# VectorE's low halves one step after ScalarE's high halves, and loads handed out one per step, in a hybrid decoder layer

## The chip, the core and the metric

The kernel runs on one core of a Trainium2 chip. Its engines work side by side, each through its own list of instructions in order: TensorE (PE in the rows; PEld is its loading of weights), VectorE (DVE), ScalarE (ACT), GpSimd (POOL) and SyncE (SP), which here issues most of the transfers. They wait for each other by semaphores. The metric is the device time of one execution in microseconds (us), the median of the runs.

## What is computed

One decoder layer over 2048 prompt tokens and 8 sequences of 4 sample tokens (2080 tokens of width 1024). The part that the change touches is the feed-forward block at the end (width 3072):

```python
h = rmsnorm(x, p['g_ffn'])
uf = h @ p['w_ffn_gate']
uf_ext = jnp.concatenate([ffn_hist.astype(x.dtype), uf], axis=1)
uc = causal_dwconv(uf_ext, p['conv_f_w'], p['conv_f_b'])
x = x + (jax.nn.gelu(uc) * (h @ p['w_ffn_up'])) @ p['w_ffn_down']
```

All is float32. Ahead of this block come the input projection, a recurrent and an attention branch, and the output projection, which the change leaves alone.

## The kernel before

**Products.** A float32 product is made of three passes: each operand is split into a high part (a rounded copy, by ScalarE) and a low part (the operand less its high part, by VectorE), and TensorE adds hi·hi, lo·hi and hi·lo. Weights are split into `w_hi` and `w_lo`, the moving operands into `b_hi` and `b_lo`.

**Gate and up.** The tokens are taken in three pairs of two halves of 348 columns (`PAIRS`). For each of 24 tiles of the width 3072 (`FT`) there is a macro, i = 0 to 71 over all pairs; a macro has seven products, k = 0 to 6, each of 12 matmuls. The seven come from a fast scheme (seven block products in place of eight) and use seven moving operands, named B11, B21, B22 and T1 to T4; the T's are sums of blocks. This text writes i.k for step k of macro i, so 47.6 is the last step of macro 47. Products k = 2 and 5 belong to the macro before.

**The operands of the next pair.** At the end of a pair (macros 23 and 24, and 47 and 48) the seven operands are split anew: the table `HANDOVER` says at which step each slot has become free. There ScalarE copies the high part (line 1204, 128x1392) and VectorE subtracts (line 1878, `split_moving`), both at the same step: VectorE waits for `mh_ready` before the subtraction. TensorE waits for `ml_ready` where it first uses the operand, five or six steps later. For the first pair the first four are made before gate and up begin, the other three in macro 0 (`FIRST`). At the end of macro 71 the first two operands of the down product are split in the same way (`DOWN_BEGINS`, `split_group`, lines 1361 and 2059).

**What hangs on what in a step.** ScalarE splits the weight seven products ahead, VectorE six ahead, so VectorE's subtraction needs what ScalarE made a step earlier. Besides, in macro i, ScalarE copies product sums out of PSUM (`p1s` at k = 1, `p5s` at 4, `u2s` at 5), applies the first tap of the convolution (line 1290, at k = 2 from `gx`, at 6 for the macro before) and the gelu; VectorE adds `gx` at k = 2 (line 2003) and k = 6 (line 2019), the other taps at k = 3 and 0 (line 1983), the gated products (`uca`, `ucb`, lines 2046 and 2052) and `upb` at k = 0 (line 2012). TensorE may not begin product i.2 before `upb` of the macro before has freed its bank, nor i.6 before `u2s` of macro i is copied.

**Transfers.** SyncE goes through a loop over the macros: stores of finished rows, loads of weights for the macros ahead (`stage`, and the stored weight sums `s_sum`), and the preparation of sums of down weights (`d_raw`, loaded in one macro of three, stored in another). At the end of macro 56 it loads six blocks of gated rows for the down product (`load_part`, line 532, 696 KB each), at the end of macro 64 six blocks of the residual (`load_res`, line 535), each six in a row.

Of the kernel before, what the change touches and what calls it, by code (L numbers as in the profile page):

```python
# [36 lines left out]
FT = FF // P  # L37
# [5 lines left out]
CHUNKS = 5  # L43
# [27 lines left out]
PAIRS = len(PAIR_AT)  # L71
MACROS = PAIRS * FT
# [45 lines left out]
DOWN_BEGINS = {4: 0, 5: 1}  # L118
# [49 lines left out]
def build(nc, a, o):  # L168
    with ExitStack() as ctx:
# [335 lines left out]
        def b_split(p, j):  # L505
            return KD * CHUNKS + 7 * p + (B11, B21, T1, T2, T3, T4, B22).index(j) + 1
# [16 lines left out]
        def ff_complete(e, macros):  # L523
            for u in range(2):
                e.wait_ge(ffa_stored[u], X0 + 16 * (macros // 2))
                e.wait_ge(ffb_stored[u], X0 + 16 * (macros // 2))
# [7 lines left out]
        def load_res(e, p, n):  # L534
            e.dma_start(res[p % 2][n][:], a["x1"][:, n, PAIR_AT[p]:PAIR_AT[p] + 2 * HALF]).then_inc(low_loaded if n >= KN else top_loaded, 16)
# [59 lines left out]
        def _(e):  # L595
# [220 lines left out]
            for i in range(MACROS):  # L816
                load_s(i + 1, 2)
                load_gate(i + 2)
                store_s(i, 3)
                store_s(i + 1, 0)  # L820
                if 0 <= i - 2:
                    store_b(i - 2)
                store_s(i + 1, 1)
                if 0 <= i - 1:
                    store_a(i - 1)
                load_up(i + 2)
                store_s(i + 1, 2)
                load_s(i + 2, 0)
                load_s(i + 2, 1)
                load_s(i + 1, 3)  # L830
                if d_unit(i, 0) is not None:
                    load_d(d_unit(i, 0))
                if d_unit(i, 2) is not None:
                    store_d(d_unit(i, 2))
                if i == 2 * FT + 8:
                    e.wait_ge(ml_ready, b_split(PAIRS - 1, B22))
                    e.wait_ge(summed_t, 4 * PAIRS)
                    ff_complete(e, FT)
                    for j in range(2):
                        for g in range(KQ):  # L840
                            load_part(e, 0, j, g)
                if i == 2 * FT + 16:
                    e.wait_ge(d_stored, D0 + 64 * D_UNITS)
                    for half_ in range(2):
                        e.wait_ge(x1_stored[half_], 16 * CHUNKS)
                    for n in range(6):
                        load_res(e, 0, n)

            def store_y(p, h, k):
                last = p == PAIRS - 1 and h == 0  # L850
# [636 lines left out]
        def _(e):  # L1487
# [654 lines left out]
            for i in range(MACROS + 1):  # L2142
                for k in range(7):
                    if has_product(i, k):
                        ahead_of = number_of(i, k) + LO_AHEAD
                        if ahead_of < PRODUCTS:
                            split_weight(ahead_of)
                        else:
                            split_down(ahead_of - PRODUCTS)
                    if k == 1 and i < FT:  # L2150
                        sum_s(i, 3)
                    if k == 1 and i + 1 < FT:
                        sum_s(i + 1, 0)
                    if k == 2 and i + 1 < FT:
                        sum_s(i + 1, 1)
                    if k == 4 and i + 1 < FT:
                        sum_s(i + 1, 2)
                    if k == 0 and 0 <= i - 1 < MACROS:
                        c22(i - 1)
                    if k == 0 and 0 <= i - 2:  # L2160
                        taps_second(i - 2)
                    if k == 2 and i < MACROS:
                        c11(i)
                    if k == 2 and 0 <= i - 2:
                        ff_second(i - 2)
                    if k == 3 and 0 <= i - 1 < MACROS:
                        ff_first(i - 1)
                    if k == 3 and i < MACROS:
                        taps_first(i)
                    if k == 6 and 0 <= i - 1 < MACROS - 1:  # L2170
                        c12(i - 1)
                    for r, at, j in ((1, 4, 0), (1, 6, 1), (2, 2, 2), (2, 4, 3)):
                        if k == at and d_unit(i, r) is not None:
                            sum_d(d_unit(i, r), j)
                    if (i, k) == (0, 0):
                        sum_t(0, 3)
                    if handover(i, k):
                        split_moving(*handover(i, k))
                    if k == 5 and i % FT in (12, 14, 16, 18) and i < 2 * FT:
                        sum_t(i // FT + 1, i % FT // 2 - 6)  # L2180
                    if (i, k) == (1, 4):
                        rstd_of(CHUNKS - 1)
                    if 2 <= i < 6 and k in (4, 5):
                        normed(CHUNKS - 1, 2 * (i - 2) + k - 4)
                    if i == MACROS - 1 and k in DOWN_BEGINS:
                        split_group(DOWN_BEGINS[k])

            for t in range(HALVES + 18):
                if t == 0:
# [692 lines left out]
```

## Time and profile before

| | us |
|---|---|
| median of 3 runs | 2669.14 |
| lowest and highest run | 2665.87, 2674.26 |
| the profiled execution, its own time | 2666.6 |
| its span, first to last instruction | 2664.9 |

Some 1.7 us of the profiled execution lie around its span. In a row of the timeline the columns are start, duration, engine, line, operation, what it writes and reads, the shape and a count; behind it in brackets the idle time of the engine ahead of it and whose work ended that. A matmul's record is about twice as long as the distance to the next start, since matmuls are pipelined.

### The profile page before, as it was taken

What the parts mean: (1) busy time and instruction counts of PE and PEld (TensorE: products, weight loads), DVE (VectorE), ACT (ScalarE), POOL (GpSimd) and SP (SyncE); (2) the same over time, 40 slices, a digit from 0 to 9 for tenths busy, and PEclk for the clock granted to TensorE, in tenths of its full rate; (3) what the DMA queues carried; (4) which work ended last, traced back from release to release, by engine and by line L of the source; (5) the groups of instructions that cost most, each with busy time, mean ns of one, the idle gap of its engine ahead of it and who ended that gap; (6) DMA issues with size and microseconds to landing.
All of it is one profiled execution on the core that took longest, in us unless ns stands there. A gap on an engine that the chain in (4) does not pass through costs nothing.

```text
span 2664.9 us, 45502 instructions
## 1 busy us (share of the span) xinstructions
PE 2549.9 (96%) x15730; PEld 2482.7 (93%) x15730; DVE 2149.9 (81%) x3921; ACT 1579.8 (59%) x3067; POOL 480.5 (18%) x619
## 2 busy tenths in 40 slices
PE   8999999978799999989999999999999999999997
PEld 7899999967688989989999999999999999999997
DVE  7999999768876776799888877878777667897877
ACT  6776677667567754455555655556555555555553
POOL 1333433467611430000000000000000000000000
PEclk9999999979899999999999999999999999999999
DMA  5344344466575438865755567675686565858642
GB/s 182 114 168 167 124 166 140 143 198 217 186 261 168 127 113 294 322 213 189 243 186 184 175 215 255 212 228 191 220 270 199 191 224 182 270 174 274 218 139 94
DMA packets 268559, 521.89 MB, mean 196 GB/s; under 512 B 30532, under 2 KB 125636, under 8 KB 264244
## 3 DMA queue, kind: packets, MB, share of 16 engines
q1 hardware_dynamic: 205584, 429.41, 49.5%
q10 hardware_dynamic: 58932, 72.60, 8.3%
q0 software_dynamic: 3824, 17.07, 1.6%
q8 instruction: 123, 2.02, 0.3%
q14 instruction: 96, 0.79, 0.1%
HBM read 404.07 MB, written 114.92 MB: 195 GB/s over the span
## 4 chain that ended last, share of the span: by engine, by line
PE 74%; DVE 14%; issue 4%; DMA 4%; ACT 3%; POOL 1%; SPq 0%; ACTq 0%; DVEq 0%; POOLq 0%
PE bank L2706 11%; PE bank L2707 11%; PE bank L2708 11%; PE bank L2745 6%; PE bank L2746 6%; PE bank L2747 6%; PE bank L2511 4%; PE bank L2433 4%; PE bank L2435 3%; PE bank L2434 3%; PE bank L2540 2%; DVE w_lo L1497 2%; PE bank L2523 2%; PE bank L2539 1%; DVE d L1660 1%
## 5 line engine op out<-in xcount | busy, mean ns | idle before, releaser
L2706 PE MATMUL bank<-b_hi,w_hi 128*128 128x348 f32 x2016 | 651.8, 323 | 22.1 <-DVE upb L2012 10.5
L2708 PE MATMUL bank<-b_hi,w_lo 128*128 128x348 f32 x2016 | 649.9, 322 | 0.0
L2707 PE MATMUL bank<-b_lo,w_hi 128*128 128x348 f32 x2016 | 649.4, 322 | 0.0
L2706 PEld LDWEIGHTS bank<-b_hi,w_hi 128*128 128x128 f32 x2016 | 380.5, 189 | 26.1 <-DVE w_lo L1912 12.1
L2707 PEld LDWEIGHTS bank<-b_lo,w_hi 128*128 128x128 f32 x2016 | 380.1, 189 | 0.0
L2708 PEld LDWEIGHTS bank<-b_hi,w_lo 128*128 128x128 f32 x2016 | 380.0, 188 | 0.0
L2745 PE MATMUL bank<-b_hi,w_hi 128*128 128x348 f32 x1008 | 325.8, 323 | 0.0
L2746 PE MATMUL bank<-b_lo,w_hi 128*128 128x348 f32 x1008 | 323.9, 321 | 0.0
L2747 PE MATMUL bank<-b_hi,w_lo 128*128 128x348 f32 x1008 | 323.3, 321 | 0.0
L2433 PE MATMUL bank<-h_hi,w_hi 128*128 128x416 f32 x800 | 286.7, 358 | 18.9 <-DVE h_lo L1510 18.9
L2435 PE MATMUL bank<-h_hi,w_lo 128*128 128x416 f32 x800 | 284.1, 355 | 0.0
L2434 PE MATMUL bank<-h_lo,w_hi 128*128 128x416 f32 x800 | 281.4, 352 | 0.0
L1367 ACT ACTIVATE w_hi<-stage 128x512 fp32r<-128x512 f32 x252 | 158.8, 632 | 192.8 <-PE bank L2747 187.4
L1912 DVE TENSOR_TENSOR w_lo<-s_sum,w_hi 128x512 fp32r<-128x512 f32 x288 | 198.2, 691 | 85.0 <-ACT w_hi L1244 77.0
L1244 ACT ACTIVATE w_hi<-s_sum 128x512 fp32r<-128x512 f32 x288 | 180.7, 628 | 73.8 <-PE bank L2708 61.4
L1497 DVE TENSOR_TENSOR w_lo<-stage,w_hi 128x1024 fp32r<-128x1024 f32 x140 | 192.2, 1373 | 35.5 <-ACT w_hi L884 35.0
L2087 DVE TENSOR_TENSOR w_lo<-stage,w_hi 128x512 fp32r<-128x512 f32 x252 | 172.9, 689 | 47.9 <-ACT w_hi L1367 44.7
L1068 ACT ACTIVATE pm<-pm,st 128x256 f32<-128x256 f32 (+1 forms) x384 | 173.4, 453 | 61.5 <-DVE st L1680 52.8
L1680 DVE CUSTOM_DVE_ANT_0 pm<-bank,band 128x256 f32<-128x256 f32 (+1 forms) x384 | 124.5, 362 | 86.9 <-PE bank L2511 86.4
L2745 PEld LDWEIGHTS bank<-b_hi,w_hi 128*128 128x128 f32 x1008 | 189.3, 188 | 0.5
L2746 PEld LDWEIGHTS bank<-b_lo,w_hi 128*128 128x128 f32 x1008 | 189.2, 188 | 0.5
L2747 PEld LDWEIGHTS bank<-b_hi,w_lo 128*128 128x128 f32 x1008 | 189.1, 188 | 0.0
(290 smaller groups left out, 5461.2 us busy)
## 6 DMA issues: line engine op xcount, KB each, us to landing
stage<-in_w SPq DMA_DIRECT2D x236, 512.0 KB, 4.1
s_sum<-weight_sums SPq DMA_DIRECT2D x192, 256.0 KB, 2.9
stage<-in_w SPq DMA_DIRECT2D x156, 256.0 KB, 3.5
past<-in_past SPq DMA_DIRECT2D x32, 1152.0 KB, 7.2
stage<-down_weight_sums SPq DMA_DIRECT2D x144, 256.0 KB, 2.8
weight_sums<-s_sum SPq DMA_DIRECT2D x96, 256.0 KB, 4.4
R<-gated_rows ACTq DMA_DIRECT2D x30, 696.0 KB, 7.4
gated_rows<-ucb SPq DMA_DIRECT2D x72, 174.0 KB, 2.7
```

Source lines behind the costliest of these rows:

```text
L1244: e.activation(half(w_hi, q), raw_weight(i, k), ACT.Copy).then_inc(hi_ready, 1)
L1497: e.tensor_tensor(w_lo[s][:], stage[s % STAGE][:], w_hi[s][:].bitcast(F32), ALU.subtract).then_inc(lo_ready, 1)
L1912: e.tensor_tensor(half(w_lo, q), raw_weight(i, k), half(w_hi, q).bitcast(F32), ALU.subtract).then_inc(lo_ready, 1)
L2433: e.matmul(out, w_hi[s][:, k], hi, start=start, stop=False)
L2434: e.matmul(out, w_hi[s][:, k], lo, start=False, stop=False)
L2435: return e.matmul(out, w_lo[s][:, k], hi, start=False, stop=stop)
L2706: e.matmul(out, hi, b_hi[j][:, kb], start=begins and kb == 0, stop=False, skip_group_check=True)
L2707: e.matmul(out, hi, b_lo[j][:, kb], start=False, stop=False, skip_group_check=True)
L2708: last = e.matmul(out, lo, b_hi[j][:, kb], start=False, stop=kb == KH - 1, skip_group_check=True)
L2745: e.matmul(out, hi, b_hi[j][:, kb], start=begins and g == 0 and kb == 0, stop=False, skip_group_check=True)
L2746: e.matmul(out, hi, b_lo[j][:, kb], start=False, stop=False, skip_group_check=True)
L2747: last = e.matmul(out, lo, b_hi[j][:, kb], start=False, stop=g == KQ - 1 and kb == KH - 1, skip_group_check=True)
```

## The change

Two things are moved; no work is added or taken away. VectorE's part of each handover (`split_moving`, and `split_group` at the end of gate and up) is issued at the step after the one at which ScalarE makes the high part, behind that next step's own work. And SyncE issues the six `load_part` and the six `load_res` one at the end of each macro, from 56 and from 64 on, with the waits that stood ahead of the six now ahead of the first.

```diff
-                if i == 2 * FT + 8:
-                    e.wait_ge(ml_ready, b_split(PAIRS - 1, B22))
-                    e.wait_ge(summed_t, 4 * PAIRS)
-                    ff_complete(e, FT)
-                    for j in range(2):
-                        for g in range(KQ):
-                            load_part(e, 0, j, g)
-                if i == 2 * FT + 16:
-                    e.wait_ge(d_stored, D0 + 64 * D_UNITS)
-                    for half_ in range(2):
-                        e.wait_ge(x1_stored[half_], 16 * CHUNKS)
-                    for n in range(6):
-                        load_res(e, 0, n)
+                if 2 * FT + 8 <= i < 2 * FT + 8 + 2 * KQ:
+                    if i == 2 * FT + 8:
+                        e.wait_ge(ml_ready, b_split(PAIRS - 1, B22))
+                        e.wait_ge(summed_t, 4 * PAIRS)
+                        ff_complete(e, FT)
+                    j, g = divmod(i - 2 * FT - 8, KQ)
+                    load_part(e, 0, j, g)
+                if 2 * FT + 16 <= i < 2 * FT + 22:
+                    if i == 2 * FT + 16:
+                        e.wait_ge(d_stored, D0 + 64 * D_UNITS)
+                        for half_ in range(2):
+                            e.wait_ge(x1_stored[half_], 16 * CHUNKS)
+                    load_res(e, 0, i - 2 * FT - 16)
...
-                    if handover(i, k):
-                        split_moving(*handover(i, k))
+                    before = (i, k - 1) if k else (i - 1, 6)
+                    if handover(*before):
+                        split_moving(*handover(*before))
...
-                    if i == MACROS - 1 and k in DOWN_BEGINS:
-                        split_group(DOWN_BEGINS[k])
+                    if i == MACROS - 1 and k - 1 in DOWN_BEGINS:
+                        split_group(DOWN_BEGINS[k - 1])
```

VectorE at the second handover, from step 47.1 on, before (`b_lo` is the low part of a moving operand, `w_lo` that of a weight):

```order
L1912 TENSOR_TENSOR w_lo<-stage,w_hi 128x512
L1878 TENSOR_TENSOR b_lo<-hp,b_hi 128x1392
L1912 TENSOR_TENSOR w_lo<-stage,w_hi 128x512
L2003 TENSOR_TENSOR gx<-p1s,bank 128x348
L2052 TENSOR_TENSOR ucb<-upb,ucb 128x348
L1878 TENSOR_TENSOR b_lo<-hp,b_hi 128x1392
L1912 TENSOR_TENSOR w_lo<-stage,w_hi 128x512
L2046 TENSOR_TENSOR uca<-bank,uca 128x348
L1983 SCALAR_TENSOR_TENSOR uca<-gx,cf,uca 128x348 x2
```

and now:

```order
L1912 TENSOR_TENSOR w_lo<-stage,w_hi 128x512 x2
L2003 TENSOR_TENSOR gx<-p1s,bank 128x348
L2052 TENSOR_TENSOR ucb<-upb,ucb 128x348
L1878 TENSOR_TENSOR b_lo<-hp,b_hi 128x1392
L1912 TENSOR_TENSOR w_lo<-stage,w_hi 128x512
L2046 TENSOR_TENSOR uca<-bank,uca 128x348
L1983 SCALAR_TENSOR_TENSOR uca<-gx,cf,uca 128x348 x2
L1878 TENSOR_TENSOR b_lo<-hp,b_hi 128x1392
```

The first `b_lo` has moved behind `w_lo`, `gx` and `ucb` of step 47.2, the second behind `w_lo`, `uca` and the taps of 47.3; the list of ScalarE is the same as before.

VectorE at the end of gate and up, step 71.4 on, before:

```order
L2087 TENSOR_TENSOR w_lo<-stage,w_hi 128x512
L2059 TENSOR_TENSOR b_lo<-R,b_hi 128x1392
L2087 TENSOR_TENSOR w_lo<-stage,w_hi 128x512
L2059 TENSOR_TENSOR b_lo<-R,b_hi 128x1392
L2087 TENSOR_TENSOR w_lo<-stage,w_hi 128x512
L2019 TENSOR_TENSOR gx<-bank,u2s 128x348
```

and now:

```order
L2087 TENSOR_TENSOR w_lo<-stage,w_hi 128x512 x2
L2059 TENSOR_TENSOR b_lo<-R,b_hi 128x1392
L2087 TENSOR_TENSOR w_lo<-stage,w_hi 128x512
L2019 TENSOR_TENSOR gx<-bank,u2s 128x348
L2059 TENSOR_TENSOR b_lo<-R,b_hi 128x1392
```

Each `b_lo` has gone behind the next step's `w_lo`, the second behind `gx` too; `upb` follows in both.

SyncE at the end of macro 56, before:

```order
L753 DMA d_raw<-in_w 128x512 x4
L532 DMA R<-gated_rows 128x4x348 x6
L794 DMA s_sum<-weight_sums 128x512
L710 DMA stage<-in_w 128x1024
L812 DMA gated_rows<-ucb 128x348
```

and now:

```order
L753 DMA d_raw<-in_w 128x512 x4
L532 DMA R<-gated_rows 128x4x348
L794 DMA s_sum<-weight_sums 128x512
L710 DMA stage<-in_w 128x1024
L812 DMA gated_rows<-ucb 128x348
L807 DMA gated_rows<-uca 128x340
L774 DMA stage<-in_w 128x512
L794 DMA s_sum<-weight_sums 128x512 x3
L532 DMA R<-gated_rows 128x4x348
```

Between two of the six loads there now stand the transfers of a macro.

## Rows read from the trace of the kernel before

**Rows 1.** Part 1 of the page: busy time, share of span and instructions by engine.

```profile
PE 2549.9 (96%) x15730; PEld 2482.7 (93%) x15730; DVE 2149.9 (81%) x3921; ACT 1579.8 (59%) x3067; POOL 480.5 (18%) x619
```

**Rows 2.** TensorE's waits, 1480 to 1530 us (first handover): total, times, longest.

```profile
PE bank L2706 <- DVE upb L2012: 2.6, 2, 1.4
PE bank L2706 <- ACT u2s L1327: 1.8, 2, 1.2
```

**Rows 3.** The same, 1815 to 1855 us (second handover).

```profile
PE bank L2706 <- DVE upb L2012: 3.1, 2, 2.0
PE bank L2706 <- ACT u2s L1327: 1.4, 2, 0.9
```

**Rows 4.** Timeline of TensorE around one of these waits, ahead of product 47.6.

```profile
1826.04 0.32 PE L2708 MATMUL bank<-b_hi,w_lo 128*128 128x348 f32 x1
1827.23 0.40 PE L2706 MATMUL bank<-b_hi,w_hi 128*128 128x348 f32 x1 [0.88 <-ACT u2s L1327]
```

**Rows 5.** Timeline of VectorE, steps 47.1 to 47.3.

```profile
1819.49 1.61 DVE L1878 TENSOR_TENSOR b_lo<-hp,b_hi 128x1392 fp32r<-128x1392 f32 x1 [2.34 <-ACT b_hi L1204]
1821.02 0.68 DVE L1912 TENSOR_TENSOR w_lo<-stage,w_hi 128x512 fp32r<-128x512 f32 x1
1821.62 0.51 DVE L2003 TENSOR_TENSOR gx<-p1s,bank 128x348 f32<-128x348 f32 x1
1822.04 0.52 DVE L2052 TENSOR_TENSOR ucb<-upb,ucb 128x348 f32<-128x348 f32 x1
...
1826.69 1.19 DVE L1983 SCALAR_TENSOR_TENSOR uca<-gx,cf,uca 128x348 f32<-128x348 f32 x2
```

**Rows 6.** Timeline of ScalarE, steps 47.2 to 47.5.

```profile
1819.36 0.62 ACT L1244 ACTIVATE w_hi<-stage 128x512 fp32r<-128x512 f32 x1
1822.16 0.68 ACT L1290 ACTIVATE uca<-gx,cf 128x348 f32<-128x348 f32 x1 [2.19 <-DVE gx L2003]
1822.75 1.35 ACT L1204 ACTIVATE b_hi<-hp 128x1392 fp32r<-128x1392 f32 x1
1824.01 0.62 ACT L1244 ACTIVATE w_hi<-s_sum 128x512 fp32r<-128x512 f32 x1
1824.53 0.44 ACT L1343 ACTIVATE p5s<-bank 128x348 f32<-128x348 f32 x1
...
1826.65 0.44 ACT L1327 ACTIVATE u2s<-bank 128x348 f32<-128x348 f32 x1
```

**Rows 7.** The six loads of gated rows: SyncE's timeline, and their time to landing.

```profile
1954.61 7.22 SPq L532 DMA_DIRECT2D R<-gated_rows  x6
...
DMA to landing us min/median/max: 7.0/10.2/11.2
```

**Rows 8.** Loads of `s_sum` (line 794): the nine before 1953 us, then the one behind.

```profile
DMA to landing us min/median/max: 2.6/2.8/4.5
...
DMA to landing us min/median/max: 10.0/10.0/10.0
```

**Rows 9.** Who waited for it: ScalarE's timeline, and TensorE's waits of 1950 to 1980 us.

```profile
1971.95 0.63 ACT L1244 ACTIVATE w_hi<-s_sum 128x512 fp32r<-128x512 f32 x1 [6.78 <-DMA s_sum<-weight_sums]
...
PE bank L2706 <- DVE upb L2012: 2.5, 1, 2.5
```

**Rows 10.** Timeline of VectorE and TensorE at the end of gate and up.

```profile
2154.28 1.61 DVE L2059 TENSOR_TENSOR b_lo<-R,b_hi 128x1392 fp32r<-128x1392 f32 x1 [1.95 <-ACT b_hi L1361]
...
2156.79 1.61 DVE L2059 TENSOR_TENSOR b_lo<-R,b_hi 128x1392 fp32r<-128x1392 f32 x1 [0.30 <-ACT b_hi L1361]
...
2159.34 0.51 DVE L2012 TENSOR_TENSOR upb<-bank,p5s 128x348 f32<-128x348 f32 x1
...
2160.00 0.40 PE L2706 MATMUL bank<-b_hi,w_hi 128*128 128x348 f32 x1 [2.31 <-DVE upb L2012]
```

**Rows 11.** Second handover, and behind rows 10: busy by engine, PEclk, DMA share, GB/s.

```profile
1826.00:1855.00 29.00, 24.48 (x150) 23.46 (x149) 27.05 (x42) 18.96 (x32) 1.40 (x4) 1.00 0.58 187
...
2160.70:2163.90 3.20, 3.20 (x13) 3.20 (x12) 2.30 (x6) 1.49 (x3) 0.00 (x0) 0.50 0.20 73
```

## The prediction

> **What bounds the kernel now.** I began with the busy times: TensorE works 96% of the span [rows 1], so only what it waits for can be won. Next I listed its waits ahead of line 2706, the first matmul of a gate-and-up product. Besides a few at the start of macro 0, which hang on copies that stand behind a subtraction the change leaves in place, they sit in four places: the first handover, 2.6 + 1.8 = 4.4 us in four waits [rows 2]; the second, 3.1 + 1.4 = 4.5 us in four [rows 3]; one of 2.5 us at macro 58 [rows 9]; one of 2.31 us at step 72.2, the second last product [rows 10]. A wait costs more than its idle time: in rows 4 the last matmul ahead starts at 1826.04, the next could have started 0.16 later (the distance between matmuls that run on), and starts at 1827.23, and its own record is 0.40 long instead of 0.32. That is 1.03 + 0.08 = 1.11 us for 0.88 idle, so 0.23 on top of each. The handovers cost 4.4 + 0.9 = 5.3 and 4.5 + 0.9 = 5.4 us, macro 58 2.7.
>
> What makes the handovers wait is a ping-pong. VectorE stands 2.34 us until ScalarE has made B11's high part, then starts the low part at 1819.49, and only at 1821.62 adds `gx` [rows 5]. ScalarE's tap needs `gx` and stands 2.19 us for it, to 1822.16; all that is queued behind it, two high parts and the copies `p5s` and `u2s`, comes late, `u2s` at 1826.65 [rows 6]. TensorE waits for `u2s` [rows 4], and some steps later for `upb`.
>
> **Part 1, low parts one step later, at the handovers.** Nothing is added: seven subtractions of 1.53 us (from the start at 1819.49 to the next at 1821.02 [rows 5]) stay on VectorE, ScalarE's list is unchanged. What goes is the standing. I go through the second handover with the rows' distances: `w_lo` 0.60, a short addition 0.42 [rows 5], two taps 1.1 (they last 1.19 [rows 5], with some overlap), a low part 1.53; on ScalarE a tap 0.59, a high part 1.26, `w_hi` 0.52 [rows 6]. TensorE without waits goes at 12 x 0.16 = 1.91 a product: 47.6 is due at 1826.20, 48.2 at 1831.93, 48.6 at 1839.57, 49.2 at 1845.3. A product's last record ends 0.16 behind the next one's earliest start, and from `u2s`'s end (1827.09) to TensorE's start it took 0.14 [rows 4, 6].
>
> VectorE is idle from 1817.15 (1819.49 less 2.34). The `w_lo` of 47.2 needs only what ScalarE made at 47.1 ahead of B11's high part, and fits in there. Then `gx` starts when product 47.1 is finished, 1826.20 - 4 x 1.91 + 0.16 = 1818.72, and B11's low part runs from 1819.6 to 1821.1: its high part is ready (it ended at 1819.46). ScalarE's `w_hi` ends at 1819.98 and finds `gx`, so the tap starts at 1820.0 instead of 1822.16. `u2s` came 4.49 us behind the tap [rows 6]; now that is 1824.5, just behind the end of product 47.4. It ends at 1824.95, due 1826.06: this wait goes, with 1.1 to spare.
>
> What is late next is VectorE itself, which now carries the low parts one behind the other. From 1821.1: `w_lo`, one addition, taps, B21: 1824.8; the `w_lo` of 47.4 and 47.5, T1: 1827.5; `w_lo`, addition, T2: 1830.05; `w_lo` and `upb` (0.52): 1831.2. Due 1831.8, 0.6 to spare. Taps, `w_lo`, T3, `w_lo`, `gx`: 1835.45. ScalarE's tap of 48 follows, then `w_hi`, T4's high part, `p5s`, `w_hi` and `u2s` (0.59 + 0.52 + 1.26 + 0.4 + 0.52 + 0.44): 1839.2, due 1839.4, 0.2 to spare. The next `upb` ends at 1844.0, due 1845.2. After that VectorE has caught up. The low parts themselves are not late: T3's, at 1834.3, is wanted at 48.6, the others have longer. So all four waits go here, 5.4 us. The first handover has the same list, with some small pieces more for the sample columns (macro 23 has them, 24 has not), so its margins are about 0.2 smaller: 5.3 us, with one margin of about zero. I set 0.5 us against both for margins worked out from rounded distances. From both sides: 10.7 if all goes; if VectorE's queue costs half of it again, 5.3; 0 if the standing merely moves.
>
> **Part 2, the end of gate and up.** The first low part still starts at 2154.28 (its high part is ready no sooner), ends for the next at 2155.81; `w_lo` 2156.41, `gx` 2156.83, second low part (ready since 2156.79 [rows 10]) 2158.36, `upb` 2158.88, TensorE at 2159.0 instead of 2160.00: 1.0 us. About 1.3 of the wait stays. Behind the wait of 2.31 us TensorE's clock was granted at 0.50, that is 1.2 GHz instead of 2.4: 13 matmuls in 3.20 us [rows 11] that take 13 x 0.16 = 2.1 at the upper level, 1.1 lost. In the second handover, whose waits reach 2.0, the clock stayed at 1.00 [rows 3, 11], so I count on the lower level going with the shorter wait; if not, 1.1 us stay. Bounds 1.0 and 2.1; I take 2.1.
>
> **Part 3, loads one per step.** SyncE issued six loads in 7.22 us, which landed 7.0 to 11.2 us after their issue [rows 7]. The load of weight sums queued behind landed after 10.0 us, the nine before it after 2.6 to 4.5 [rows 8]; ScalarE stood 6.78 us for it, from 1965.17 to 1971.95, and with it VectorE's `upb` and TensorE, 2.5 us [rows 9]. Now one load lies in front: the first landed at 1954.61 + 7.0 = 1961.6. From there to the sums' landing, shortly before 1971.95, five more (696 KB each) and the sums (256 KB) took 10.3 us, so 1.9 a load and 0.7 for the sums: these land at about 1962.3, wanted at 1965.2. The wait goes, 2.7 us. The other five macros carry the same 1.9 us more in the queue, against 2.9 to spare; where sums are stored instead of loaded I expect the same, an estimate from these rows. The six residual loads cost no wait before, and I count nothing for them. Bounds: 2.7 won, or a loss (below).
>
> The order of landing matters here. In rows 8 the later load landed behind the six earlier ones. The Trainium skill, "DMA: Bandwidth & Descriptors", section "Queues, rings and completion order", says that completion is not FIFO per issuing engine, because later data may be written before earlier data. By that rule the sums need not have waited for the burst and part 3 would win nothing: the sum would be 2.7 us smaller. The 10.0 against 2.6 to 4.5 us speaks for an order, so I stay with the row.
>
> **The sum.** 5.3 + 5.4 - 0.5 + 2.1 + 2.7 = 15.0 us, all on TensorE's own path, since it works without a break behind these places. The profiled execution took 2666.6, so 2651.6 for one like it. It lies 2.5 below the median of the runs, 2669.14; with that as the base the median comes to 2654.1, and I predict 2654. Changes of less than 0.3% (8.0 us) can't be told from none in a measurement of this kernel.
>
> **Rivals.** First, half comes back: VectorE's queue in the handovers is so tight (0.2 us or none to spare) that `u2s` or `upb` comes late again, for instance because an engine is held a little longer in each hand-over. It speaks for it that VectorE gains no time, only order, and that seven low parts are 7 x 1.53 = 10.7 us in some 13 steps. Against it: three of the four margins are over half a microsecond, and a lag costs only what exceeds the margin. 2654 + 5.3 = 2659.5.
>
> Second, the change does not do what it says: VectorE's wait only moves to the next instruction, because `w_lo` of the next step stands on ScalarE as well. Then 10.2 us are not won: 2664, within 0.3%. Against it: that `w_lo` needs a `w_hi` which is ahead of the high part on ScalarE.
>
> Third, slower: each of the twelve single loads stands in front of the weight loads of the next macro, where before two macros bore all. It decides when a load delays the sums by over 2.9 us instead of 1.9. If each of twelve macros then cost what macro 58 did, 12 x 2.7 = 32.4 against 12.3 won elsewhere: 2669 + 20 = 2689. If only the six larger ones did, 16.2 - 12.3: 2673, within 0.3%. Against it: the residual loads are half as large, and six of them in a row made no wait.
>
> **Chances.** Forecast 0.68, half back 0.15, wait only moved 0.11, loads slower 0.03, something else 0.03. The range takes in the forecast with the scatter of the runs (3 us below the median, 5 above) and the first rival: 2647 to 2663. Faster by over 0.3% (below 2661.1): 0.82; within 0.3%: 0.14; slower: 0.04.
>
> **What would show it.** Right: no waits of VectorE's `b_lo` for `b_hi` of over 0.5 us at 23 and 47, no waits of TensorE for `u2s` or `upb` in steps 23.6 to 25.2 and 47.6 to 49.2, loads of sums behind each gated-rows load landing within 8 us, no wait at 58.2, about 1.3 us left at 72.2 at the upper clock; the two waits of macro 0 as before. Wrong: TensorE's waits at 24.6 and 48.6 are the first to come back; a wait at each of macros 57 to 62 would mean that the loads collide; a clock of 0.50 behind 72.2 takes 1.1 us off the gain.

## The result, and the profile after

The changed kernel takes 2652.78 us (median of 8 runs, 2643.85 to 2658.64), the kernel before 2667.99 (8 runs, 2662.64 to 2674.26). The ratio of the runs is 0.9938, with a 95% interval of 0.9926 to 0.995: 13.3 to 19.7 us faster, 15.2 by the medians. Predicted were 2654 us and a gain of 15.0. The runs of either kernel scatter over 12 to 15 us, so that the two agree to 0.2 us is luck; the pieces below are the better test.

The page shows little of it, since TensorE was busy 96% of the span before [rows 1] and is so after:

```profile
PE 2548.9 (96%) x15730; PEld 2484.1 (94%) x15730; DVE 2149.9 (81%) x3921; ACT 1576.5 (59%) x3067; POOL 486.2 (18%) x619
...
L2707 PE MATMUL bank<-b_hi,w_hi 128*128 128x348 f32 x2016 | 650.1, 322 | 9.6 <-ACT u2s L1327 5.2
```

The second row is the first matmul's line (2706 before, 2707 now; the two matmuls behind it are 2708 and 2709). The 9.6 us behind the second bar are all that TensorE still stands at this line in the whole of gate and up, in three waits. These are the answers for 1170 to 1196 us (macro 0) and for 2140 to 2156 (the end):

```profile
PE bank L2707 <- ACT u2s L1327: 5.2, 1, 5.2
PE bank L2707 <- ACT p1s L1336: 3.0, 1, 3.0
...
PE bank L2707 <- DVE upb L2012: 1.3, 1, 1.3
```

The same question over both handovers and over macro 58 has an empty answer, where [rows 2, 3, 9] had nine waits of 11.4 us together. TensorE runs through the second handover without a gap; this is the stretch from the first matmul of product 47.0 (1812.32) to that of 50.0, with busy times by engine, PEclk, DMA share and GB/s:

```profile
1812.32:1852.48 40.16, 40.16 (x254) 40.16 (x253) 38.80 (x59) 29.70 (x49) 4.09 (x6) 1.00 0.65 208
```

40.16 us for 3 macros x 7 products x 12 matmuls is 0.159 a matmul, the full pace. VectorE, third in the row, is busy 38.80 of the 40.16: it has become nearly as tight as TensorE there.

How the standing went is read on the two engines that had stood for each other in [rows 5, 6]. VectorE, steps 47.1 to 47.3, after:

```profile
1816.35 0.52 DVE L2003 TENSOR_TENSOR gx<-p1s,bank 128x348 f32<-128x348 f32 x1 [0.21 <-PE bank L2709]
1816.79 0.52 DVE L2052 TENSOR_TENSOR ucb<-upb,ucb 128x348 f32<-128x348 f32 x1
1817.21 1.60 DVE L1878 TENSOR_TENSOR b_lo<-hp,b_hi 128x1392 fp32r<-128x1392 f32 x1
1818.73 0.69 DVE L1912 TENSOR_TENSOR w_lo<-stage,w_hi 128x512 fp32r<-128x512 f32 x1
```

and ScalarE:

```profile
1816.96 0.61 ACT L1244 ACTIVATE w_hi<-stage 128x512 fp32r<-128x512 f32 x1
1817.47 0.67 ACT L1290 ACTIVATE uca<-gx,cf 128x348 f32<-128x348 f32 x1
...
1822.32 0.46 ACT L1327 ACTIVATE u2s<-bank 128x348 f32<-128x348 f32 x1
```

None of these rows has a bracket that names the other engine: `gx` now stands ahead of B11's low part, so the tap doesn't wait for it (2.19 us before), and the low part finds its high part (2.34 before). Nowhere in the program does a low part of line 1878 wait any more; before, eleven of them stood 15.1 us. Over macros 47 to 49, VectorE's standing for ScalarE fell from 5.7 us to 0.7 (now one `w_lo`, in front of the rows above). ScalarE's taps still stand 6.9 us for `gx` there (9.2 before), but no copy that TensorE waits for comes late by it.

To see where the time came from, I measured gate and up in pieces, each from the record of the first matmul of one product to that of another (like 1812.32 above). The last column ends with the first matmul of down.

| us | 0.0 to 1.0 | 1.0 to 23.0 | 23.0 to 26.0 | 26.0 to 47.0 | 47.0 to 50.0 | 50.0 to 57.0 | 57.0 to 60.0 | 60.0 to 72.2 | 72.2 to down | sum |
|---|---|---|---|---|---|---|---|---|---|---|
| before | 22.09 | 295.34 | 45.48 | 281.12 | 45.60 | 93.71 | 42.87 | 163.11 | 5.43 | 994.75 |
| after | 20.65 | 294.83 | 40.14 | 281.12 | 40.16 | 93.71 | 40.16 | 162.11 | 3.88 | 976.76 |
| gain | 1.44 | 0.51 | 5.34 | 0 | 5.44 | 0 | 2.71 | 1.00 | 1.55 | 17.99 |

The five places on which the prediction counted gave 5.34 + 5.44 + 2.71 + 1.00 + 1.55 = 16.04 us. The 1.95 of the first two columns can't be put down to the change: among the profiles below, macro 0 takes 20.99 to 23.02 us where its low parts stand as before, and 20.65 to 23.02 where they stand as after. It goes with the granted clock: around macro 0 TensorE ran at 1.2 GHz for 10.2 us in the profile of before and for 6.8 us in that of after. Over all profiles with this macro 0, macros 0 to 22 take 315.5 to 315.7 us where the lower clock lasted 6.8 us, 316.5 to 317.8 where it lasted 10.2, and about 318.5 where it lasted 17.1. Down took 484.87 us in both. In the two profiled executions (2666.60 and 2654.18) only 12.4 of the 17.99 us show. What lies ahead of gate and up, which the change leaves alone, took 4.9 us longer in the profile of after (gate and up starts at 1175.58 instead of 1170.68; the profiles below have it between 1170.4 and 1176.8). And from the start of down's last matmul to the end it took 15.6 us instead of 14.9: the clock fell to 1.2 GHz there before the last two matmuls of the program, which start 0.74 us apart instead of 0.40. That stretch is 14.9 us in loads only too, and 15.2 to 15.9 in all other profiles; whether the change has to do with it is open. So the experiments are read from these pieces, which from macro 23 on repeat to 0.1 us wherever two kernels share a stretch (but for the clock at the end), rather than from times.

### The profile page after: what moved, and what is told of

Its sections match the earlier page's. It is cut to its first block, busy times and chain, and to the rows that moved or that the text cites. A ratio compares the mean times of both kernels' runs of the same rounds, so it can differ in the third digit from the quotient of the medians.

```text
span 2652.5 us, 45502 instructions
## 1 busy us (share of the span) xinstructions
PE 2548.9 (96%) x15730; PEld 2484.1 (94%) x15730; DVE 2149.9 (81%) x3921; ACT 1576.5 (59%) x3067; POOL 486.2 (18%) x619
## 4 chain that ended last, share of the span: by engine, by line
PE 78%; DVE 12%; DMA 3%; issue 3%; ACT 2%; POOL 1%; SPq 0%; DVEq 0%; ACTq 0%; POOLq 0%
PE bank L2707 12%; PE bank L2708 12%; PE bank L2709 12%; PE bank L2746 6%; PE bank L2747 6%; PE bank L2748 6%; PE bank L2512 4%; PE bank L2434 4%; PE bank L2436 4%; PE bank L2435 4%; PE bank L2541 2%; PE bank L2524 2%; DVE w_lo L1497 2%; PE bank L2540 1%; DVE d L1660 1%
## 5 line engine op out<-in xcount | busy, mean ns | idle before, releaser
L2708 PEld LDWEIGHTS bank<-b_lo,w_hi 128*128 128x128 f32 x2016 | 379.2, 188 | 0.0
L2709 PEld LDWEIGHTS bank<-b_hi,w_lo 128*128 128x128 f32 x2016 | 379.0, 188 | 0.0
L2087 DVE TENSOR_TENSOR w_lo<-stage,w_hi 128x512 fp32r<-128x512 f32 x252 | 172.3, 687 | 48.2 <-ACT w_hi L1367 45.2
L2416 POOL COPY carry<-gx 128x2 f32<-128x2 f32 x72 | 27.6, 383 | 893.3 <-DVE gx L2019 893.3
L884 ACT ACTIVATE w_hi<-stage 128x1024 fp32r<-128x1024 f32 x140 | 147.5, 1053 | 72.5 <-PE bank L2436 45.9
```

Of the source, the lines that this page charges most:

```text
L2708: e.matmul(out, hi, b_lo[j][:, kb], start=False, stop=False, skip_group_check=True)
L2709: last = e.matmul(out, lo, b_hi[j][:, kb], start=False, stop=kb == KH - 1, skip_group_check=True)
```

## The experiments

Theory: three separate gains, all on TensorE's path: the handovers by the order of `gx` and the low part on VectorE, macro 58 by the loads, 72.2 by the two low parts for down. Rivals: the parts overlap or take back from one another; VectorE's work, not its standing, or the loads made the handover waits; the clock, not the order, gave part of the gain.

### One part of the change at a time

**Handover only.** The kernel before with this edit alone:

```diff
-                    if handover(i, k):
-                        split_moving(*handover(i, k))
+                    before = (i, k - 1) if k else (i - 1, 6)
+                    if handover(*before):
+                        split_moving(*handover(*before))
```

> The kernel before with the low parts of the three handovers one step later, and nothing else: the loads stay in rows of six, the first two operands of the down product are split as before. My theory (VectorE standing for the high parts starts the ping-pong): all eight waits of TensorE at 23.6 to 25.2 and 47.6 to 49.2 are gone, the waits at 58.2 (2.5 us) and 72.2 (2.3 us) stay; gate and up, 994.8 us from its first matmul to the first of down in the trace of before, shrinks by 10.7 us to 984. Rival (VectorE's work, not its standing, makes the waits): half or more of the eight waits stay, gate and up 989 or longer. Rival (the loads caused the handover waits too): nothing changes.

Measured: 2658.83 us (10 runs; before, on the same chip, 2667.26, 19 runs), ratio 0.9967, 0.9951 to 0.9984. Gate and up 984.33 us; the two handovers take 40.15 and 40.16, as in the whole change; macro 58 (42.81) and the end (163.10, 5.44) stay as before. TensorE's waits of 1935 to 1985 us:

```profile
PE bank L2707 <- DVE upb L2012: 2.4, 1, 2.4
```

**Loads only.** The kernel before with one gated-rows load and one residual load per macro:

```diff
-                    for j in range(2):
-                        for g in range(KQ):
-                            load_part(e, 0, j, g)
+                    j, g = divmod(i - 2 * FT - 8, KQ)
+                    load_part(e, 0, j, g)
...
-                    for n in range(6):
-                        load_res(e, 0, n)
+                    load_res(e, 0, i - 2 * FT - 16)
```

> The kernel before with the loads for down one per macro, and nothing else. My theory: only the wait at 58.2 goes, gate and up is 2.7 us shorter, 992.1 us; the weight sums behind each load of gated rows land within 8 us; the eight handover waits and that at 72.2 stay as they were. Rival (single loads collide with the weight loads): waits at some of 57.2 to 62.2 instead of the one at 58.2, gate and up as long as before or longer.

Measured: 2662.49 us (10 runs), ratio 0.9979, 0.9966 to 0.9992. Gate and up 988.64, some 3.5 less than expected. Macros 57 to 59 take 40.16 instead of 42.87 us: 2.71, the whole wait. The weight sums behind the six loads land after 3.6 to 7.6 us (within 8 expected). The handovers stay (45.47 and 45.59). What else is shorter goes with the clock: 1.84 in macros 0 to 22 (1.2 GHz for 6.8 us instead of 10.2), and 1.53 behind the wait at 72.2, which is as long as before. That wait, and the stretch behind it (busy times by engine, PEclk, DMA share, GB/s), in this kernel:

```profile
2155.16 0.40 PE L2706 MATMUL bank<-b_hi,w_hi 128*128 128x348 f32 x1 [2.30 <-DVE upb L2012]
...
2155.10:2159.10 4.00, 3.94 (x25) 3.97 (x26) 3.32 (x6) 1.74 (x4) 0.00 (x0) 1.00 0.30 110
```

and in the kernel with the handover only:

```profile
2150.95 0.40 PE L2707 MATMUL bank<-b_hi,w_hi 128*128 128x348 f32 x1 [2.30 <-DVE upb L2012]
...
2150.90:2156.40 5.50, 5.45 (x25) 5.48 (x26) 3.40 (x6) 1.84 (x4) 0.00 (x0) 0.69 0.43 146
```

The same idle time of 2.30 us, and behind it the clock once at 1.00 throughout and once at 0.69 on the mean, that is partly at 1.2 GHz, as in [rows 11]. So the lower clock isn't tied to the length of this wait alone.

**Start of down only.** The kernel before with the two low parts for down one step later:

```diff
-                    if i == MACROS - 1 and k in DOWN_BEGINS:
-                        split_group(DOWN_BEGINS[k])
+                    if i == MACROS - 1 and k - 1 in DOWN_BEGINS:
+                        split_group(DOWN_BEGINS[k - 1])
```

> The kernel before with only the two low parts at the end of gate and up one step later. My theory: the wait at 72.2 falls from 2.3 to 1.3 us and everything else stays; gate and up is 1.0 us shorter, and another 1.1 to 1.5 if the clock keeps its upper level behind it. Rival: the second low part then delays the first products of down, and a wait appears there.

Measured, one run: 2671.47 us, of no use for some 2 us. In the trace the stretch from 60.0 to 72.2 takes 162.11 instead of 163.11, and the wait at 72.2 is 1.31 us; behind it the clock stays at 1.00 and the last stretch takes 3.88. Macros 0 to 22 aside, everything else is as before, and down takes as long as before, so the rival is out. The three parts' own stretches (5.33 + 5.44, 2.71 and 1.00) add up to 14.48, the whole change's without the clock (5.34 + 5.44 + 2.71 + 1.00) to 14.49: in gate and up nothing overlaps and nothing is given back.

### How much room VectorE has left

The changed kernel, with B11's low part computed twice at the second and third pair, for one more subtraction of 1.5 us at the very start of the handover:

```diff
+                if p and j == B11:
+                    e.tensor_tensor(b_lo[j][:], raw_operand(j), b_hi[j][:].bitcast(F32), ALU.subtract).then_inc(gw_zeroed, 1)
+                    e.wait_ge(gw_zeroed, p + 1)
```

> The changed kernel, with the low part of B11 computed twice at the second and third handover (pairs 2 and 3), about 1.6 us more on VectorE each time; the result is the same. It measures how much room the changed order leaves. In the trace of the changed kernel upb ends 0.42 us (first) and 0.63 us (second handover) before TensorE needs it at step 2 of the next macro. My theory (a lag costs only what exceeds the room): waits of about 1.2 and 1.0 us at 24.2 and 48.2, little (under 0.4 us) at 24.6 and 48.6, since TensorE is later by then too; gate and up 2.4 to 3.4 us longer than in the changed kernel (976.8). Rival (room is larger than the rows say, because waits are short anyway): no wait. Rival (a lag is passed back and forth between ScalarE and VectorE and grows): more than 3.2 us per handover.

Measured: 2653.76 us (one run), gate and up 980.82. TensorE's waits at the first handover (1475 to 1520 us) and at the second (1800 to 1850); its line is 2710 here:

```profile
PE bank L2710 <- DVE upb L2015: 1.1, 1, 1.1
...
PE bank L2710 <- DVE upb L2015: 0.9, 1, 0.9
```

They sit at 24.2 and 48.2 (1.06 and 0.87 us, 1.2 and 1.0 expected). The added subtraction holds VectorE for 1.64 us (from its start, at 1815.36 in the second handover, to the next at 1817.00), since the one behind waits for it. In the changed kernel `upb` had 0.42 and 0.62 us to spare there, about what the prediction had worked out (some 0.2 less than 0.6, and 0.6). So `upb` comes 1.2 and 1.0 us late, and TensorE loses 1.32 and 1.11 us at this step. Another 0.3 us goes at 24.6 and 48.6, in idle times of 0.08 us, too short for the list of waits. The two stretches are 1.63 and 1.41 longer, 3.04 together: past half a microsecond, work put on VectorE's queue reaches TensorE, and in the end nearly all of it does. Gate and up is 4.06 us longer than in the changed kernel (2.4 to 3.4 expected); 0.99 of that is in macros 0 to 22, where the clock was at 1.2 GHz for 10.2 us instead of 6.8.

### How many loads may stand in a row

The changed kernel with the six gated-rows loads in two groups of three:

```diff
-                if 2 * FT + 8 <= i < 2 * FT + 8 + 2 * KQ:
+                if 2 * FT + 8 <= i < 2 * FT + 10:
...
-                    j, g = divmod(i - 2 * FT - 8, KQ)
-                    load_part(e, 0, j, g)
+                    for g in range(KQ):
+                        load_part(e, 0, i - 2 * FT - 8, g)
```

> The changed kernel with the six gated-rows loads as two groups of three, at macros 56 and 57, instead of one per macro. By my theory (the loads on SyncE's queue are served in order, 1.9 us for each large load in front of the weight sums): with one in front the sums landed before 1965.2 of the time of the kernel before, when they are wanted; with three they land at about 1962.3 + 3.8 = 1966.1, so ScalarE stands about 0.9 us for them. TensorE had 6.78 - 2.47 = 4.3 us of slack against ScalarE there, so it waits for nothing: gate and up stays at 976 to 978 us, the stretch from macro 57 to macro 60 at 40.2 us. By the rival (any group of loads in a row makes TensorE wait, in proportion to its size): a wait of about 1.2 us in each of macros 57 and 58, the stretch at about 42.5.

Measured: 2654.31 us (one run). Macros 57 to 59 take 40.16 us, so TensorE waits for nothing. Loads of weight sums, from issue to landing, behind one gated-rows load (the changed kernel, 1946 to 1949 us), then behind the first and the second group of three; and ScalarE's wait for the first of these:

```profile
DMA to landing us min/median/max: 7.0/7.0/7.0
...
DMA to landing us min/median/max: 9.3/9.3/9.3
...
DMA to landing us min/median/max: 10.1/10.1/10.1
...
ACT w_hi L1244 <- DMA s_sum<-weight_sums: 1.7, 1, 1.7
```

ScalarE stands 1.7 us (0.9 expected), and this is covered. Six in a row made ScalarE stand 6.78 and TensorE 2.47 [rows 9], so about 6.78 - 2.47 = 4.3 us of lateness are free there; three loads use 1.7 of them. Single loads were more than was needed. Gate and up as a whole, 979.79, is 3.0 longer than in the changed kernel, all of it in macros 0 to 22 (23.02 + 295.48 against 20.65 + 294.83), where the clock was at 1.2 GHz for 17.1 us instead of 6.8.

### Which of the seven low parts matters

The changed kernel with only some of the seven one step later, the others in their old steps. The edit, here for B11 alone:

```diff
-                    if handover(*before):
-                        split_moving(*handover(*before))
+                    if handover(*before) and handover(*before)[1] == B11:
+                        split_moving(*handover(*before))
+                    if handover(i, k) and handover(i, k)[1] != B11:
+                        split_moving(*handover(i, k))
```

> The changed kernel with only the low part of B11, the first of the seven, one step later; the other six stand again in the step of their high parts, as in the kernel before. By my theory the ping-pong starts at B11's low part (VectorE stands 2.34 us, and ScalarE's tap then 2.19) and the later waits are its echo: VectorE still stands about 0.9 us for B21 and 0.4 for T3, but TensorE keeps almost nothing of the waits at the handovers, macros 23 to 25 and 47 to 49 take 40.2 to 41 us each, gate and up 977 to 978.5. By the rival (each low part's standing costs by itself, B11's is 2.34 of about 5.7 us in a handover): six tenths of the 10.8 us come back, some 43.3 us for either stretch, gate and up about 983.

Measured: 2656.40 us, the handovers 43.11 and 43.31, gate and up 984.01. Here my theory fell: the later waits are no echo of the first. TensorE's waits in the second handover (1810 to 1860 us; its line is 2709 in these kernels):

```profile
PE bank L2709 <- DVE upb L2012: 2.0, 1, 2.0
PE bank L2709 <- ACT u2s L1327: 0.6, 1, 0.6
```

The waits at 47.6 (0.88) and 48.2 (1.12) have gone; those at 48.6 and 49.2 stand at 0.57 and 1.95, as they were before. (At the first handover 23.6 has gone and 24.2 has shrunk from 1.26 to 0.34.) The rival's number came out (43.3), but not by its reckoning: the waits did not all shrink by a share, at the second handover two went whole and two stayed whole. VectorE's timeline shows why the third stayed:

```profile
1824.88 1.60 DVE L1878 TENSOR_TENSOR b_lo<-t_sum,b_hi 128x1392 fp32r<-128x1392 f32 x1
1826.40 0.69 DVE L1912 TENSOR_TENSOR w_lo<-s_sum,w_hi 128x512 fp32r<-128x512 f32 x1
1827.00 0.52 DVE L2019 TENSOR_TENSOR gx<-bank,u2s 128x348 f32<-128x348 f32 x1
...
1830.05 1.61 DVE L1878 TENSOR_TENSOR b_lo<-hp,b_hi 128x1392 fp32r<-128x1392 f32 x1 [0.40 <-ACT b_hi L1204]
...
1842.27 1.61 DVE L1878 TENSOR_TENSOR b_lo<-hp,b_hi 128x1392 fp32r<-128x1392 f32 x1 [1.41 <-ACT b_hi L1204]
1843.80 0.68 DVE L1912 TENSOR_TENSOR w_lo<-s_sum,w_hi 128x512 fp32r<-128x512 f32 x1
1844.40 0.52 DVE L2012 TENSOR_TENSOR upb<-bank,p5s 128x348 f32<-128x348 f32 x1
```

T2's low part (1824.88) stands ahead of the `gx` of step 47.6 (the expectation for B11 and T2 below calls it 48.0); ScalarE's tap waits for that `gx` (to 1827.55, 3.01 us idle), T3's high part stands behind the tap, and T3's low part (1830.05) waits for it. A second round of the same kind, and at 1842.27 a third: B22's low part stands 1.41 us and `upb` stands behind it. The new theory was that each round is closed by one low part. Three more runs, with the same edit for other sets:

B11 and B22:

> The changed kernel with the low parts of B11 and B22 (the first and the last of the seven) one step later, the other five as in the kernel before. With B11 alone, TensorE's waits at 48.6 (0.57 us, for u2s) and 49.2 (1.95, for upb) had stayed as they were before. Theory now: each round of the ping-pong is one of its own, closed by the low part that stands ahead of a result which the other engine, or TensorE, wants: B22's low part stands for its high part (1.4 us) ahead of upb. Then the wait at 49.2 goes with B22 and the one at 48.6 stays: macros 47 to 49 take 41.0 us (43.31 with B11 alone), 23 to 25 about 41.5, gate and up about 980. Rival (the second half hangs on the lag that the parts between have built up by 48.6): 49.2 still waits over 1 us, 47 to 49 take 42 or more.

Measured: 2652.98 us, the handovers 41.54 and 41.11, gate and up 979.31. The second handover has one wait left, the one at 48.6; 49.2 has gone with B22:

```profile
PE bank L2709 <- ACT u2s L1327: 0.6, 1, 0.6
```

B11 and T2:

> The changed kernel with the low parts of B11 and T2 (the first and the fourth) one step later, the other five as in the kernel before. Theory: T2's low part stood ahead of gx at 48.0; behind it, gx comes some 1.5 us earlier, ScalarE's tap and T3's high part with it, VectorE doesn't stand for T3 (0.4 us with B11 alone), and u2s of 48 comes about 1 us earlier: the wait at 48.6 (0.57) goes, the one at 49.2 (1.95) shrinks to about 1.2, since B22's low part still stands ahead of upb. Macros 47 to 49 about 41.5 us (43.31 with B11 alone), gate and up about 981. Rival (T3's own low part ahead of gx at 48.2 makes the wait at 48.6): both waits stay as they are, 43.3.

Measured: 2661.54 us, the handovers 42.63 and 42.82, gate and up 984.92. The wait at 48.6 has all but gone with T2, as expected (0.08 us of idle time are left); the one at 49.2 did not shrink to 1.2, it stayed whole, and so the second handover takes 42.82 instead of the expected 41.5:

```profile
PE bank L2709 <- DVE upb L2012: 1.9, 1, 1.9
```

T2's round and B22's are independent even in this: an earlier `gx` at 47.6 gives the round of 49.0 nothing, and B22's low part still stands 1.41 us (read from this kernel's timeline, too). All this is with B11 already moved; T2 and B22 were not moved without it.

B11, T2 and B22:

> The changed kernel with the low parts of B11, T2 and B22 one step later, the other four as in the kernel before. Theory: these three break the three rounds of the ping-pong in a handover, and the other four parts cost nothing where they stand: no wait of over 0.3 us at the handovers, 40.2 to 40.5 us for macros 47 to 49, as with all seven late (40.16), gate and up 977 to 978.5. Rival (VectorE's lag from the other four adds up): a wait of 0.5 us or more stays at 48.6 or 49.2, 41 us or more.

Measured: 2653.97 us, the handovers 41.06 and 40.64, gate and up 978.39. In the second handover no wait is listed; 0.48 us more than with all seven late are left at 48.2 and 48.6, in distances between matmuls that are 0.08 to 0.24 us longer than 0.16. At the first handover one wait of 0.35 at 24.2 stays, and the stretch is 0.92 longer. So the expectation was missed by a little: 0.35 us of wait (none over 0.3 expected), 40.64 for macros 47 to 49 (40.2 to 40.5 expected). The rival's 0.5 us at 48.6 or 49.2 did not show. Three low parts carry 4.42 of 5.34 us at the first handover and 4.96 of 5.44 at the second; the other four are worth the rest, at the steps that wait for `upb` (24.2, 48.2) and `u2s` (24.6, 48.6). Which of the four gives it was not tested.

### A version beyond the change, and the changed kernel again

Three more splits moved behind what is waited for: T3 and T4 of the first pair (high and low part) behind copies of macro 0, and down's second low part behind the last `upb`.

```diff
-FIRST = {(0, 0): T3, (0, 3): T4, (0, 6): B22}
+FIRST = {(0, 1): T3, (0, 5): T4, (0, 6): B22}
...
-                    if i == MACROS - 1 and k - 1 in DOWN_BEGINS:
-                        split_group(DOWN_BEGINS[k - 1])
+                    if (i, k) in ((MACROS - 1, 5), (MACROS, 0)):
+                        split_group(0 if k else 1)
```

> The changed kernel with two further shifts of low parts. At the first pair T3 is split in step 0.1 and T4 in 0.5 instead of 0.0 and 0.3, so that neither the high part on ScalarE nor the low part on VectorE stands ahead of the copies of macro 0 that TensorE waits for: the wait of 3.0 us at 0.4 should go, the one of 5.2 at 0.6 shrink to about 4.5. At the end the second low part for down stands behind the last upb instead of ahead of it: the wait at 72.2 shrinks from 1.3 to about 0.6. Together about 4 us off gate and up (976.8 to about 972.5 us), so about 2649 against 2653 for the changed kernel. By the rival (macro 0 waits for the sums of weights and the copies anyway, whatever stands in front) the wait only moves from 0.4 to 0.6 and gate and up stays at about 976.

> The changed kernel unaltered, beside the others on the same chip: about 2653 us, gate and up 976 to 979 us (the stretches of the handovers, of macro 58 and of the step 72.2 to within 0.1 us as before; macro 0 and the clock behind it may differ by 2 us).

Measured on one chip: this version 2646.13 us (6 runs, 2643.46 to 2652.93), ratio to the kernel before 0.992, 0.9899 to 0.9941; the changed kernel 2654.09 (6 runs, 2647.79 to 2658.42), ratio 0.9944, 0.9922 to 0.9965; before 2668.32 (11 runs). The intervals of the two overlap, and six runs each say little about a few microseconds; the traces say more. Waits of this version in macro 0 and at the end:

```profile
PE bank L2707 <- ACT u2s L1327: 5.1, 1, 5.1
...
PE bank L2707 <- DVE upb L2012: 0.7, 1, 0.7
```

The wait of 3.0 us at 0.4 has gone, the one at 72.2 went from 1.31 to 0.7; macro 0 takes 17.22 us (never under 20.65 in the other profiles) and 60.0 to 72.2 takes 161.51 instead of 162.11. The wait at 0.6 stayed at 5.1, where 4.5 was expected. Gate and up 973.10 against 977.86 of the changed kernel beside it: 4.8 us. About 1 us of this is the clock, which was at 1.2 GHz around macro 0 for 6.8 us in this profile and 10.2 in that one. Against the first profile of the changed kernel (976.76, also 6.8 us) the gain is 3.66 us, a little less than the 4 expected and 0.14% of the whole.

## Why the prediction was right, step by step

**The handovers (5.3 + 5.4, less 0.5).** Measured 5.34 + 5.44, and with the handover part alone 5.33 + 5.44. The walk through the second handover holds to 0.2 us. In the profile of after its product 47.0 starts 2.40 us earlier (1812.32 against 1814.72); with that added:

| | predicted | after, + 2.40 |
|---|---|---|
| B11's low part starts | 1819.6 | 1819.61 |
| ScalarE's tap | 1820.0 | 1819.87 |
| `u2s` starts | 1824.5 | 1824.72 |
| product 47.6 | 1826.20 | 1826.19 |
| `upb` of 47 ends | 1831.2 | 1831.17 |

The margins were about right too: 0.87 us for `u2s` at 47.6 (1.1 predicted; it now follows the tap by 4.85 us instead of 4.49), 0.62 for `upb` at 48.2 (0.6), 0.31 at 48.6 (0.2), 1.2 at 49.2 (1.2), and 0.10 at 24.6 (about zero). The allowance of 0.5 was not needed. The first rival (half comes back) had its mechanism in that tight queue, and the added low part shows it: the waits came back mainly at 24.2 and 48.2, though, and only by 0.08 us at 24.6 and 48.6, where the prediction looked for them first. The second rival (the standing only moves to `w_lo`) is out: a `w_lo` stands 0.7 us now where the low parts stood 5.7, and TensorE not at all.

**What the prediction missed in the mechanism** is that it told of one ping-pong, at B11, and took the waits behind it as what comes late from there. The runs with some of the parts show three rounds at the second handover: B11 makes the waits at 47.6 and 48.2, T2 the one at 48.6, B22 the one at 49.2. It cost nothing in the sum, because the change moves all seven; a change that had moved B11 alone would have been predicted at some 10 us and given 2.37 + 2.29 = 4.7.

**The end of gate and up (1.0).** 2.31 us of wait became 1.31 us, the stretch 1.00 shorter, as worked out.

**The clock (1.1).** This is the mis-sized term: 1.55. [rows 11] counts 13 matmuls in 3.20 us because it counts those that reach into the window; by their starts the lower clock lasted from 2160.56 to 2163.99, 3.43 us for 12 matmuls that take 1.91 at the upper level, that is 1.5 us. And its cause is not shown. The prediction tied the fall to the length of the wait, because waits of up to 2.0 us had left the clock up. It overlooked the wait of 2.47 us at 58.2 in the same trace, which is longer than the one at 72.2; behind it the clock stayed at 1.00 (busy times by engine, PEclk, DMA share, GB/s):

```profile
1974.00:1978.00 4.00, 4.00 (x26) 4.00 (x27) 3.96 (x8) 2.92 (x7) 0.00 (x0) 1.00 0.96 376
```

It stayed so behind all three waits of 2.38 to 2.47 us at 58.2 (before, handover only, start of down only). Behind one of 2.30 or 2.31 us at 72.2 it went to 1.2 GHz in two of three profiles (before, handover only), not in the third (loads only); behind one of 1.31 or 1.32 us at 72.2 in none of nine, behind 0.7 not in the one. That fits a shorter wait lowering the chance at this place, but what decides stays open. So this term came in partly by luck, and in an execution of the kernel before that kept its clock it is nothing.

**The loads (2.7).** 2.71. The weight sums landed at 1954.24 in after's profile; its loads of `d_raw` ahead are 7.84 us earlier than before's (1944.68 against 1952.52), so 1962.1 on the old scale, 1962.3 predicted. The third rival (single loads delay every macro) is out: the sums behind the six single loads landed after 3.6 to 7.5 us, ScalarE did not wait for them, and even three loads in a row don't reach TensorE. On the order of landing, the rows keep to it: behind three loads the sums landed after the third (1958.55, then 1959.16 in the trace of that run), 1.9 us per load as worked out. The rule of the Trainium skill, "DMA: Bandwidth & Descriptors", section "Queues, rings and completion order", that completion is not FIFO per issuing engine, does show in these traces, but for stores alone. Of the 1303 transfers that SyncE issues, 3 to 7 in each profile landed ahead of an earlier one, by up to 2.2 us; every one of them is a store that passed a load, and no load passed anything. The same section of the Trainium skill also says that on each DMA engine descriptors are consumed in ring order. So the prediction read too much into the rule when it took 2.7 us to hang on it: a load behind six others in a queue lets them go first by this sentence, too.

**The sum.** 16.04 us in the trace against 15.0, the difference being mainly the clock (0.45) and the allowance (0.5). The medians moved 15.2, and the interval, 13.3 to 19.7, holds both.

## What to carry to other kernels

Where two in-order engines hand results to each other, look at each instruction that waits for the partner and ask what stands behind it in the same queue: if a result that the partner wants next is there, the two take turns standing, and it is the order, not the amount of work, that costs (here 10.8 us, with all the work kept). Putting such an instruction behind that result, as late as its reader allows, is free until the queue itself becomes the bound, so work out the margin of every reader behind it and find that point (here 0.4 and 0.6 us for `upb`). In these traces a burst of large loads on a queue delayed the load issued behind it by its own transfer time (1.9 us for each 696 KB); how many may stand in a row follows from the slack of the next load's reader.

## What the runs showed of the hardware that was not expected

The granted clock behind the same idle time of 2.30 us of TensorE, at the same place in the program, was 1.00 in one profile and fell to 1.2 GHz in two others, and behind 2.38 to 2.47 us at another place it stayed at 1.00 in three of three. The wait's length doesn't settle it.

On SyncE's queue loads landed in the order of their issue in all 13 profiles, while a few stores landed up to 2.2 us ahead of a load issued before them.

Waits of a handover reproduce to within 0.03 us from one kernel to another (1.951 us at 49.2 in three kernels, 1.948 and 1.943 in two others), while the same macro 0 took between 20.99 and 23.02 us, with its clock at 1.2 GHz for 6.8 to 17.1 us. A stretch of the trace away from the start tells 0.1 us; whole runs of one kernel scatter over 9 to 16.
